# A hybrid encoder step on one core: later low ranks and key sums among the last input units, and new orders of VectorE and ScalarE in the recurrence

**Profile.** How to read it: one execution, slowest core, us unless ns; L and a number is a source line. 1 busy time by engine, 2 the same in 40 slices (tenths; PEclk the granted TensorE clock), 3 DMA queues, 4 the chain that set the end, 5 groups by cost and what they waited for, 6 DMA issues and landing times.

```text
span 1530.9 us, 34035 instructions
## 1 busy us (share of the span) xinstructions
PE 1478.4 (97%) x14104; PEld 1412.8 (92%) x14104; DVE 1080.3 (71%) x1804; ACT 479.9 (31%) x1005; POOL 418.4 (27%) x260
## 2 busy tenths in 40 slices
PE   6999989998999999999999999999999999999999
PEld 6999877777899999999999999878999999999999
DVE  7998766775557866956947965565479679479487
ACT  4011465445123403213214313664232142141231
POOL 0000000002333243343443332121333334324332
PEclk9999999999999999999999999989999999999999
DMA  8453340002334444443444563222443444444432
GB/s 342 160 155 101 118 134 18 11 18 74 119 110 139 145 158 149 139 157 127 150 160 149 194 182 125 91 91 89 165 140 137 150 147 145 165 151 151 157 131 109
DMA packets 54561, 204.65 MB, mean 134 GB/s; under 512 B 22304, under 2 KB 24368, under 8 KB 36048
## 3 DMA queue, kind: packets, MB, share of 16 engines
q1 hardware_dynamic: 25776, 102.37, 19.3%
q0 software_dynamic: 12608, 82.99, 16.0%
q10 hardware_dynamic: 16064, 17.63, 3.7%
HBM read 193.26 MB, written 11.55 MB: 134 GB/s over the span
## 4 chain that ended last, share of the span: by engine, by line
PE 76%; DVE 9%; issue 2%; ACT 2%; DMA 1%; POOL 0%; DVEq 0%; POOLq 0%; ACTq 0%
PE PS L1507 8%; PE PS L1509 8%; PE PS L1508 8%; PE PS L1522 7%; PE PS L1524 7%; PE PS L1523 7%; PE PS L732 2%; PE PS L814 2%; PE PS L734 2%; PE PS L733 2%; PE PS L807 1%; PE PS L1026 1%; PE PS L1259 1%; PE PS L1261 1%; PE PS L1263 1%
## 5 line engine op out<-in xcount | busy, mean ns | idle before, releaser
L1507 PE MATMUL PS<-XH,WH 128*128 128x320 f32 x960 | 297.5, 310 | 2.5 <-POOL WL L598 1.4
L1508 PE MATMUL PS<-XL,WH 128*128 128x320 f32 x960 | 297.1, 310 | 0.0
L1509 PE MATMUL PS<-XH,WL 128*128 128x320 f32 x960 | 297.1, 309 | 0.0
L598 POOL TENSOR_TENSOR WL<-WR,WH 128x2048 fp32r<-128x2048 f32 x32 | 148.5, 4639 | 168.3 <-DMA WH<-in_w 168.3
L587 POOL TENSOR_TENSOR WL<-WR,WH 128x512 fp32r<-128x512 f32 x96 | 138.6, 1466 | 166.6 <-DMA WH<-in_w 79.6
L1507 PEld LDWEIGHTS PS<-XH,WH 128*128 128x128 f32 x960 | 180.3, 188 | 3.1 <-issue 3.0
L1508 PEld LDWEIGHTS PS<-XL,WH 128*128 128x128 f32 x960 | 180.3, 188 | 0.1
L1509 PEld LDWEIGHTS PS<-XH,WL 128*128 128x128 f32 x960 | 180.3, 188 | 0.0
L1522 PE MATMUL PS<-HB,WH 128*128 128x320 f32 x512 | 158.8, 310 | 2.5 <-DVE X L2887 1.8
L1524 PE MATMUL PS<-HB,WL 128*128 128x320 f32 x512 | 158.5, 310 | 0.0
L1523 PE MATMUL PS<-HB,WH 128*128 128x320 f32 x512 | 158.5, 310 | 0.0
(11 more groups left out here) (490 smaller groups left out, 3576.7 us busy)
## 6 DMA issues: line engine op xcount, KB each, us to landing
WR<-in_w SPq DMA_DIRECT2D x87, 1024.0 KB, 4.9
WH<-in_w POOLq DMA_DIRECT2D x54, 1024.0 KB, 5.5
WH<-in_w POOLq DMA_DIRECT2D x32, 768.0 KB, 4.7
X<-in_xT SPq DMA_DIRECT2D x16, 320.0 KB, 6.5
out<-X ACTq DMA_DIRECT2D x8, 320.0 KB, 2.2
x_spill<-X ACTq DMA_DIRECT2D x7, 320.0 KB, 2.3
X<-x_spill ACTq DMA_DIRECT2D x7, 320.0 KB, 5.3
u_rows<-UF ACTq DMA_DIRECT2D x4, 320.0 KB, 5.1
```

What stands on the lines that cost most here:

```text
L598: nc.gpsimd.tensor_tensor(WL[:, r], WR[:, r], WH[:, r].bitcast(F32), ALU.subtract).then_inc(w_split, 2)
L1507: mm(out, wh[:, k, wc], XH[:, k, cols], start=(k == 0), stop=False)
L1508: mm(out, wh[:, k, wc], XL[:, k, cols], start=False, stop=False)
L1509: last = mm(out, wl[:, k, wc], XH[:, k, cols], start=False, stop=(k == KT - 1))
```

**Timings so far.**

| what | value |
|---|---|
| median of 3 runs | 1531.68 us (1527.22 to 1531.79) |
| the profiled execution's own time | 1532.61 us |
| its span in the trace | 1530.9 us |
| mean granted clock of TensorE | 0.987 |
| TensorE busy | 1478.4 us (97%) |
| VectorE busy | 1080.3 us (71%) |
| ScalarE busy | 479.9 us (31%) |
| GpSimd busy | 418.4 us (27%) |
| chain that ended last | TensorE 76%, VectorE 9%, issue 2%, ScalarE 2% |

**Reference program.**

```python
def rwkv7_mix(za, shift_prev, s0, p):
    z_prev = jnp.concatenate([shift_prev[:, None], za[:, :-1]], axis=1)
    zs = za + p['mu'] * (z_prev - za)
    r, k, v, wl, al, gl = jnp.split(zs, cuts, axis=-1)
    w = -jax.nn.softplus(-(p['w0'] + jnp.tanh(wl) @ p['w2'])) - 0.5      # low rank 0
    decay = jnp.exp(-jnp.exp(w))
    a = jax.nn.sigmoid(p['a0'] + al @ p['a2'])                           # low rank 1
    g = jax.nn.sigmoid(gl) @ p['g2']                                     # gate
    kk = k * p['k_k']
    kk = kk / jnp.maximum(jnp.sqrt(jnp.sum(kk * kk, axis=-1, keepdims=True)), 1e-12)   # key sums
    k = k * (1.0 + (a - 1.0) * p['k_a'])
    b_vec = kk * a
    ...  # state recurrence over time, output o
    bonus = jnp.sum(r * k * p['r_k'], axis=-1, keepdims=True) * v
    o = (layer_norm(o) + bonus) * g
    return o, za[:, -1], s_final

def s5_mix(u, h0_re, h0_im, p):
    ...  # diagonal complex scan h, y = Re(C h) + D u
    y = jax.nn.gelu(y)
    y = y * jax.nn.sigmoid(y @ p['w_glu'])
    return y, jnp.real(h_last), jnp.imag(h_last)

def ab_layer(x, g_norm, p, shift_prev, s_rwkv, h_re, h_im):
    z = rms_norm(x, g_norm) @ p['w_in']
    oa, ... = rwkv7_mix(z[..., :A_COLS], ...)
    ob, ... = s5_mix(z[..., A_COLS:], ...)
    return x + jnp.concatenate([oa, ob], axis=-1) @ p['w_out']
```

**Modification.** The low ranks and the key sums stand at later positions of units 16 and 17. ScalarE makes the decays ahead of the root of the key sums. VectorE evacuates unit 16 ahead of the decay sums, makes the reads ahead of the inverse of the norms, and publishes pair 0's features after the removals; last columns, pair ends and the last GELU stand later. In pair 0's front TensorE does the bonus and the third set of transposes ahead of the second Gram group. On ScalarE the copies for the next pair stand behind the token copies (in pair 0 the key ones too), the gate rank behind the levels, and in pair 3 three of the splits of B's output ahead of the first level. In the fronts VectorE does chain step 5 ahead of the second masking, and in the tail it does each of two sums into X ahead of a split.

```diff
@@ -40,7 +40,7 @@
 KEYS = 80
 EXPM05 = 0.6065306597126334
 GELU_C = 0.7978845608028654
-LORA_AT, KK_AT = ((16, 24), (16, 39)), ((17, 3), (17, 9))
+LORA_AT, KK_AT = ((16, 48), (17, 12)), ((17, 18), (17, 27))
 GELU_ROOT = 0.044715 ** 0.5
 TWO_PI_HI, TWO_PI_LO = 6.28125, 0.0019353071795864769
 ROUND = 12582912.0
@@ -1127,8 +1127,6 @@
                 step(1)
                 pe.wait_ge(*((unit_evac, 2 * N_IN - 1) if p == 0 else (bonus_ready, p + 1)))
                 gram(p, 0)
-                if p == 0:
-                    bonus(0)
                 step(2)
                 if p > 0:
                     pe.wait_ge(se_ready, p)
@@ -1137,12 +1135,15 @@
                     glu(p, 0, range(0, 2))
                 step(3)
                 if p == 0:
+                    bonus(0)
+                    by_token(0, 2)
                     pe.wait_ge(bonus_ready, 1)
                 gram(p, 1)
                 if p > 0:
                     glu(p, 0, range(2, 4))
                 step(4)
-                by_token(p, 2)
+                if p > 0:
+                    by_token(p, 2)
                 step(5)
                 by_token(p, 3)
                 step(6)
@@ -1694,7 +1695,7 @@
 
             def gate_rank():
 
-                act.wait_ge(mixed, 4)
+                act.wait_ge(r_mixed, 3)
                 o(fn(TL[:, 1], TL[:, 1], ACT.Tanh, scale=0.5))
                 fn(TL[:, 1], TL[:, 1], ACT.Copy, bias=0.5, scale=0.5).then_inc(lora_act, 1)
 
@@ -1738,8 +1739,8 @@
                 mix_shift(0, RKV[:, 0])
                 squares(0)
                 low_rank(0, 1)
+                decays(0)
                 kk_root(0)
-                decays(0)
                 mix_shift(13, TL[:, 1])
                 gelu_square(3)
 
@@ -1749,7 +1750,7 @@
 
             def squares(p):
 
-                act.wait_ge(mixed, 2 * p + (2 if p == 0 else 3))
+                act.wait_ge(mixed, 2 * p + 2)
                 if p > 0:
                     act.wait_ge(feat_ready, p)
                 fn(TP[:, 4], RKV[:, 1], ACT.Square, scale=prm_col("k_k", p)).then_inc(kk_sq, 1)
@@ -1848,24 +1849,25 @@
                 for i, t in enumerate(TOK_ORDER):
                     act.wait_ge(tr_done, 5 * p + i + 1)
                     fn(TOK[:, t, 0:4].rearrange("p a c -> p (a c)"), PS[:, TOK_BANK[i], :], ACT.Copy).then_inc(tok_ready, 1)
-                    if p == 0 and i == 1:
+                    if p == 0 and i == 3:
                         gelu_tanh(3)
-                    if nxt and i == 1:
+                    if nxt and prev and i == 1:
                         next_keys(p + 1)
                     if prev and i == 2:
                         glu(p, 0)
-                    if nxt and i == 3:
-                        next_reads(p + 1)
-                if p == 0:
-                    gate_rank()
-                    act.wait_ge(shift_ready, 17)
-                    act.dma_start(o_shift, ZL[:, :, :]).then_inc(stored, 16)
+                if nxt and not prev:
+                    next_keys(p + 1)
                 if nxt:
+                    next_reads(p + 1)
                     next_values(p + 1)
                 if prev:
                     glu(p, 1)
                     state_out(p - 1)
                 bonus_bias(p)
+                if not nxt:
+                    ab_high(4)
+                    ab_high(5)
+                    ab_high(6)
                 tile_u0(p)
                 if prev:
                     act.wait_ge(oo_done, p)
@@ -1875,25 +1877,23 @@
                     squares(p + 1)
                 if prev:
                     finish_center(p - 1)
-                if not nxt:
-                    ab_high(4)
                 level_t(p, 1)
                 if nxt:
                     low_rank(p + 1, 0)
                     rate_in(p + 1)
-                else:
-                    ab_high(5)
                 level_t(p, 2)
                 if nxt:
                     low_rank(p + 1, 1)
                 else:
-                    ab_high(6)
+                    ab_high(7)
+                if not prev:
+                    gate_rank()
+                    act.wait_ge(shift_ready, 17)
+                    act.dma_start(o_shift, ZL[:, :, :]).then_inc(stored, 16)
                 tile_au(p, 0, 2)
                 if nxt:
                     decays(p + 1)
                     kk_root(p + 1)
-                else:
-                    ab_high(7)
                 if prev:
                     finish_sd(p - 1)
                 level_t(p, 3)
@@ -2395,7 +2395,7 @@
             def rates(p):
 
                 K, T4 = RKV[:, 1], TP[:, 3]
-                dve.wait_ge(mixed, 2 * p + (3 if p == 0 else 4))
+                dve.wait_ge(mixed, 2 * p + 3)
                 dve.wait_ge(wa_act, 2 * p + 2)
                 dve.wait_ge(kk_sq, p + 1)
                 if p == 0:
@@ -2406,7 +2406,7 @@
 
             def bonus_terms(p):
 
-                dve.wait_ge(r_mixed, p + 1)
+                dve.wait_ge(r_mixed, p + 1 if p < 2 else p + 2)
                 stt(BO[p % 3], RKV[:, 0], prm_col("r_k", p), RKV[:, 1], M, M).then_inc(bonus_in, 1)
 
             def kk_inverse(p):
@@ -2424,29 +2424,38 @@
                 o(tt(T5, PS[:, bank:bank + 2, :].rearrange("p a c -> p (a c)")[:, 0:T], KAPPA(p), M))
                 stt(T4, T4, 1.0, T5, A, M).then_inc(b_ready, 1)
 
-            def beta_kappa(p):
+            def beta(p):
 
                 dve.wait_ge(b_ready, p + 1)
                 dve.wait_ge(decay_exp, p + 1)
                 stt(BETA, TP[:, 3], 0.5, TP[:, 1], M, M).then_inc(bk_ready, 1)
+
+            def kappa(p):
+
+                dve.wait_ge(decay_exp, p + 1)
                 tt(KAPPA(p), RKV[:, 1], TP[:, 1], M).then_inc(bk_ready, 1)
 
+            def tokens(ap):
+                return ap.rearrange("p (a t) -> p a t", a=5)
+
+            def removals(p):
+                return stt(ARS[p % 2][:, :, 0], tokens(TP[:, 4]), -1.0, tokens(TP[:, 0]), M, M)
+
+            def reads(p):
+                return tt(ARS[p % 2][:, :, 1], tokens(RKV[:, 0]), tokens(TP[:, 2]), M)
+
+            def ends_of_decay(p):
+
+                T3 = TP[:, 2]
+                v.tensor_copy(PEND[:, p % 2, 0:NCH], T3[:, CH - 1:NP_TOK:CH])
+                return v.tensor_copy(PEND[:, p % 2, NCH:NCH + NB], T3[:, NP_TOK + ST - 1:T:ST])
+
             def reads_in(p):
 
-                T1, T3, T5 = TP[:, 0], TP[:, 2], TP[:, 4]
                 dve.wait_ge(decay_exp, p + 1)
-                five = lambda ap: ap.rearrange("p (a t) -> p a t", a=5)
-                stt(ARS[p % 2][:, :, 0], five(T5), -1.0, five(T1), M, M)
-                last = tt(ARS[p % 2][:, :, 1], five(RKV[:, 0]), five(T3), M)
-                if p == 0:
-                    last.then_inc(feat_ready, 1)
-                    evac_in(17)
-                else:
-                    o(last)
-                v.tensor_copy(PEND[:, p % 2, 0:NCH], T3[:, CH - 1:NP_TOK:CH])
-                last = v.tensor_copy(PEND[:, p % 2, NCH:NCH + NB], T3[:, NP_TOK + ST - 1:T:ST])
-                if p > 0:
-                    last.then_inc(feat_ready, 1)
+                removals(p)
+                o(reads(p))
+                ends_of_decay(p).then_inc(feat_ready, 1)
 
             def bonus(p):
 
@@ -2561,18 +2570,19 @@
                 dve.wait_ge(unit_evac, 2 * N_IN - 2)
                 last_columns(0, 10)
                 mix_in(3, 8, RKV[:, 2]).then_inc(mixed, 1)
+                evac_in(16)
                 decay_sums(0)
                 mix_in(4, 0, RKV[:, 0]).then_inc(r_mixed, 1)
-                evac_in(16)
                 rates(0)
+                dve.wait_ge(decay_exp, 1)
+                reads(0)
                 kk_inverse(0)
                 bonus_terms(0)
                 kk_scale(0)
-                beta_kappa(0)
-                reads_in(0)
-                dve.wait_ge(unit_evac, 2 * N_IN)
-                last_columns(10, A_TILES)
-                gelu_arg(3)
+                beta(0)
+                kappa(0)
+                removals(0).then_inc(feat_ready, 1)
+                evac_in(17)
 
             def tile_gm(p, g):
 
@@ -2665,14 +2675,15 @@
                 tile_gm(p, 0)
                 if p == 0:
                     bonus(0)
-                    gelu_out(3)
-                steps(3, 4)
+                    ends_of_decay(0)
+                    gelu_arg(3)
+                steps(3, 4, 5)
                 tile_gm(p, 1)
-                if p == 0:
-                    mix_in(5, 13, TL[:, 1]).then_inc(mixed, 1)
-                steps(5, 6, 7)
+                steps(6, 7)
                 tile_gm(p, 2)
                 tile_first(p, 0)
+                if p == 0:
+                    gelu_out(3)
                 if p > 0:
                     finish_1(p - 1)
                 tile_first(p, 1)
@@ -2690,6 +2701,9 @@
                     glu(p)
                 if nxt:
                     mix_in(3 * p + 7, p + 1, RKV[:, 0]).then_inc(r_mixed, 1)
+                if p == 0:
```

(9 more changed lines are left out.)

**Forecast.** TensorE was taken to set the end, with VectorE and ScalarE mattering only where it waits. Gains of 6 + 1.5 + 1 + 2 = 10.5 us from 1531.7 gave 1521 us, range 1517 to 1528.

**Outcome.** About level: a run takes 0.33% less time than it did.

The changed kernel takes 1525.18 us in the median of 20 runs (1520.6 to 1532.56), the kernel before 1530.54 us in the median of 20 (1527.22 to 1533.7). The ratio is 0.9967, with a 95% interval of 0.9957 to 0.9978: faster by about 5 us, inside the stated range.

A forecast was written before the change was run, and what follows sets the result against it.

The forecast's parts named there:

- The input stage: Units 16 and 17, ahead of pair 0: later low ranks avoid a pause costing 6.4 us; features then limit; gain 6 us.
- Pair 0's front: Ahead of pair 0's levels: columns and GELU move behind the first masking, ScalarE copies leave the token copies; gain 1.5 us.
- its way to the other side: Feature or key-sum waits lower the clock, taking back 6.4 us; later gate input and values add 5 us; about 1533 us.
- Pair 0's levels: Between pair 0's front and its end: no term of its own in the forecast gain.
- The last pair: Pair 3: the splits of B leave the gaps between levels, where ScalarE answers TensorE; gain 1 us.
- the pairs between: Pairs 1 and 2: they change little, since TensorE has its own work there; no gain summed.
- The tail: After the last pair: TensorE's 2.1 us wait goes, as the sum runs before two splits; gain 2 us.
- The sum: Whole kernel: 6 + 1.5 + 1 + 2 = 10.5 us gained, from 1531.7 to 1521.2 us.

**Why the prediction was right in its outcome, and where a step missed.**

The time lay in the stated range and moved as forecast, but 5 us instead of the 10.5 us that were summed up.

**The main cause** of the gain is the new position of the low ranks and key sums. Before, TensorE waited 3.0 us for ScalarE's tanh in unit 16 and then worked at a granted clock of 0.51 for 3.6 us and 0.63 for 4.4 us. With only the positions of the low ranks and key sums changed, there was no such wait, the clock stayed at 1.00, and the kernel took 0.9961 (0.9948 to 0.9974) of before's time, as little as the whole change (0.9967). With everything but the positions changed it took 1.0042 (1.0027 to 1.0058).

**The input stage: right.** The prediction summed 3.0 us of waiting and 3.4 us of lost clock, limited by the features to a gain of 6 us, with the last feature near 182 us. The stretch from the tanh to pair 0's first transpose went from 24.8 to 18.2 us, and the last feature ended at 181.9 us. The 3.4 us of lost clock are the size of one execution, though. In two other traces with the same wait of 3.0 us the clock in the 3.6 and the 4.4 us behind it was 0.72 and 0.84 in one, and 0.70 and 0.86 in the other, a loss of 1.7 us. The first of them, with only the tail's order changed, took 23.2 us from the tanh to the transpose. So the stretch gained 5.0 to 6.6 us, 3.0 us of it the wait and the rest clock. The Trainium skill, in "TensorE: Matmul & The Clock Gate", section "Part 1: The HAM clock gate", says that TensorE's clock drops to half after a pause and comes back with sustained work; the traces agree, with 0.51 behind the wait of 3.0 us, 0.50 behind one of 4.3 us, and 1.00 without either.

**Pair 0's front: wrong in sign.** The prediction gave it a gain of 1.5 us, by the masking ahead of the GELU and fewer ScalarE copies between the token copies. The masking did come earlier, but the stretch from the first transpose to level 0 grew from 12.3 to 13.6 us. What it missed is the order of tables on ScalarE: before, the exponentials came last ahead of the front, and the GELU's tanh ran there without a load; the change put the square root last, so the tanh loads its table (1.28 us) between the fourth and the fifth token copy, and TensorE's wait for the latter grew from 1.2 to 2.8 us. With the tanh table loaded earlier, while ScalarE is idle, the wait is 1.4 us and the stretch 12.1 us. A new wait of 0.9 us for the GELU's output ahead of the values stayed in both; the prediction had waits for the values only in its way to the other side, not in its sum. Even without the load the stretch is only 0.2 us shorter than before, not 1.5. The Trainium skill, in "ScalarE: Activation LUTs", section "Table sets: the hidden batching unit", has exp and tanh in one set and sqrt in another; the traces agree, as the tanh needs no load behind the exponentials and one of 1.28 us behind the root. The same section advises grouping calls by set: here what counts as well is which set is left loaded for the next stage.

**Pair 0's levels: a term that was left out.** The prediction put pair 0's levels at nothing in its sum and named late waits for the gate only as a way to the other side. The gate's rank (a tanh and a scaling) holds ScalarE for 1.4 us between the levels and delays the decays and the root of pair 1. At an equal granted clock of 1.00, the stretch from level 0 to the end of pair 0 takes 33.8 us with it and 32.2 us with the rank moved behind the levels, so its place costs 1.6 us. Other new orders there win some of it back: against the old orders the stretch is 0.9 us longer at equal clock. In the trace of the changed kernel itself it was 35.1 us, of which 1.3 us were a clock of 0.90.

**The last pair and the pairs between: small, not settled.** 1 us was forecast for pair 3, by moving the splits of mixer B's output out of the gaps between its levels, and it took 50.2 us after and 49.8 before. These times follow the granted clock: three traces with the old orders took 49.8 to 50.1 us at 0.97, and four with the new ones 50.2 and 50.4 us at 0.93 and 48.9 and 48.6 us at 1.00. A straight line between the latter gives 49.4 us at 0.97, an estimate of 0.5 us won, half of what was forecast; no traces at equal clock show it. Pair 1 was to change little and won 1.0 us (51.7 to 51.9 us in three traces with the old orders, 50.9 to 51.0 in four with the new ones): in its front TensorE waited twice for VectorE's chain steps before, 1.5 us in all, and once, 0.7 us, after. That is most of the 1.0 us. Pair 2 took 51.7 us before and 53.2 after, but also 53.2 with the old orders where its granted clock was 0.94 as after, and 51.2 with the new ones where it was 0.97 as before; there the new orders traded a wait of 0.7 us for a chain step for one of 0.7 us for the GLU, and gained nothing.

**The tail: right.** 2 us was forecast for the wait for a sum that now runs ahead of a split, and the stretch from the end of pair 3 to the last product went from 69.0 to 66.6 us. With the tail's order alone changed it took 66.6 us too, and the kernel 0.9984 (0.9969 to 0.9998) of before's time.

**The sum.** The forecast added up to 10.5 us, and 5.4 us lie between the medians (3.4 to 6.6 us by the interval of the ratio). By the stretches of the two traces it is 6.6 + 1.0 + 2.3 - 1.3 - 1.2 = 7.4 us; with 5.0 us for the input stage, and 0.9 us for pair 0's levels at equal clock, it is 5.0 + 1.0 + 2.3 - 1.3 - 0.9 = 6.1 us. Pairs 2 and 3 and all behind the tail are left out of both, as their differences are not shown to come from the change. What is left is not settled: single executions of the changed kernel lie 12 us apart, and its mean granted clock in them goes from 0.986 to 0.995.

**What to carry to other kernels.**

A short wait of the bounding engine can cost more than its length, if its clock falls behind it (3.0 us cost 6.4 us in one execution and 4.7 us in another): price the matmuls after the wait by the rows' granted clock, and look for a place a few products later where the operand is there. An order on one engine is tuned to positions on another; the same orders that went with the new positions made the kernel slower with the old ones. When an activation moves across a stage's end, ask which table it leaves behind and who loads the next one, and where.

**What the runs showed that I had not expected.**

The granted clock also falls where TensorE is mostly busy. In one and the same stretch, from level 0 to the end of pair 0, TensorE was busy for 90 to 93% in every trace. Its granted clock was 0.90 in the changed kernel; 0.95 in the kernel before and in the changed kernel with its tanh table loaded early; and 1.00 with the gate's rank behind the levels, with only the positions changed, and with everything but the positions changed. The last one is the same program there as the changed kernel and took 1.3 us less. Where the clock falls moves from run to run.

A pause of 4.3 us in front of the spreading back was followed by 8.2 us at a granted clock of 0.50, though TensorE was busy in all of them; the pause of 3.0 us in the kernel before was followed by 3.6 us at 0.51 and 4.4 us at 0.63, and the same pause in the kernel with only the tail changed by 3.6 us at 0.72 and 4.4 us at 0.84.
